# A thirteenth seven-product group in the conv columns, with conv pieces, gate logarithms and gate-column silus at other places

### What is the reference?

```python
h = rms_norm(x, norm_g)
proj = einsum('bsd,dn->bsn', h, w_in)
(aq, ak, av, ai, af, ao, az, bcq, bk, bv, bki, bwi, bz, cqkv, cb, ca, cz) = split(proj)
h_a = mlstm_chunked(aq, ak, av, soft_cap(ai + m_ib), soft_cap(af + m_fb))
...
qkv = silu(causal_depthwise_conv(cqkv, d_conv_w))
q_c, k_c, v_c = split(qkv, 3)
q_c, k_c = l2_normalize(q_c), l2_normalize(k_c)
beta = sigmoid(cb)
g = -exp(d_a_log) * softplus(ca + d_dt_bias)
o_c = gated_delta_chunked(q_c, k_c, v_c, g, beta)
y_c = rms_norm(o_c, d_norm_g) * silu(cz)
...
x = x + einsum('bsm,md->bsd', concat([y_a, y_b, y_c]), w_out)
```

### What does the change do?

The second conv pair gets a seventh seven-group (13 in both pairs, in place of 12), for which a seventh set of operand sums is made; the order of pieces in both pairs is another, and the conv parts and the evacuations of the pairs have other slots. The last two conv parts, of the values, go to slots 115 and 125 (their silus to 147 and 149), and the move and turn of the values go later, in GpSimd's queue and at slot 195. The norms' squares wait for 8 conv parts, not 12. The logarithms of the gates stand one behind the other on ScalarE. The two `cz` blocks are stored without their silu, which `sz` takes later in place. `ce` on ScalarE is `cx`, two to a slot.

```diff
--- before.py
+++ after.py
@@ -105,17 +105,19 @@
 COPY_FROM, COPY_EVERY = 166, 3
 PAIR_KTS = [[4, 5, 6, 7, 8, 15, 9, 14, 10, 0, 11, 1, 12, 2, 13, 3], [15, 8, 4, 5, 9, 6, 10, 7, 11, 0, 12, 1, 13, 2, 14, 3],
             [15, 8, 4, 9, 5, 10, 6, 11, 7, 12, 0, 13, 1, 14, 2, 3]]
-SEVEN = [[0, 1, 2, 3, 4, 5], [0, 1, 2, 3, 4, 5],
+SEVEN = [[0, 1, 2, 3, 4, 5], [0, 1, 2, 3, 4, 5, 6],
          [8, 9, 10, 11, 12, 13], [8, 9, 10, 11, 12, 13, 14], [8, 9, 10, 11, 12, 13, 14]]
 Y_S = [8, 9, 10, 11, 12, 13, 14]
 OUT_PAIRS = range(2, 5)
 CONV_SINGLE = 2
-CONV_ORDER = ["12S1111S11S1122S22S22S1222", "12S11S11S11S11S22S12222222"]
-X_S = [0, 1, 2, 3, 4, 5]
-CONV_SLOTS = [(33, 34, 35), (35, 37, 39), (38, 43, 45), (46, 51, 53), (72, 78, 79), (75, 87, 89),
-              (80, 91, 91), (82, 94, 94), (97, 99, 100), (99, 104, 105), (104, 105, 107), (106, 108, 109)]
+CONV_ORDER = ["1211S11S11S1122S22S22S1222", "12S11S11S11S12S2222S22S12"]
+X_S = [0, 1, 2, 3, 4, 5, 6]
+CONV_SLOTS = [(31, 40, 41), (31, 43, 45), (42, 53, 55), (49, 57, 59), (71, 77, 79), (77, 81, 83),
+              (77, 86, 88), (86, 93, 95), (104, 106, 107), (105, 108, 109), (109, 115, 147), (112, 125, 149)]
 CSQ_FROM = 110
-PAIR_SLOTS = [(59, 60, 62, 63), (88, 89, 89, 97)]
+V_FROM = 195
+PAIR_SLOTS = [(59, 61, 61, 64), (93, 94, 94, 97)]
+SILU_LATER = [W_A + W_B, W_A + W_B + 512]
 S_PIECES = [(8, 10, 11), (9, 18, 23), (12, 25, 28), (17, 26, 30), (18, 34, 42), (25, 40, 44), (46, 47, 54)]
 A_SLOTS = [(1, 4, 10), (7, 11, 18), (22, 27, 30), (34, 36, 41)]
 YD_SLOTS = [40, 43, 53, 62]
@@ -242,12 +244,15 @@
     at = CSQ_FROM
     for i in range(10):
         at = weave(at, [([("csq", i)] if i < 8 else []) + ([("cn", i - 2)] if i > 1 else [])])
+    for i in range(8):
+        woven[at + 1 + i // 2].append(("cx", i))
     g_end = weave(max(at, end("gates", 512) + 2), [(name, 0) for name in ("gt", "g1", "g2", "g3", "g4", "gb")], 2)
     at = max(weave(at + 1, [("ce", i) for i in range(8)]), g_end)
-    weave(g_end + 1, [("vd", 0), ("vd", 1)], 2)
+    weave(V_FROM, [("vd", 0), ("vd", 1)], 2)
     weave(at + 4, [("kn", 0), ("kr", 0), ("kd", 0), ("kx", 0)], 3)
     for u in range(len(UNITS)):
         at = weave(at, [("ca", u), None, ("cg", u), None])
+    weave(at + 1, [("sz", 0), ("sz", 1)], 2)
     at = weave(at + 7, [("cl", i) for i in range(len(LANE_STEPS))])
     at += 11
     at = weave(at, [("ut", 0)])
@@ -1004,17 +1009,6 @@
                 pool.wait_ge(conv_kept, 16 * 4 * M * (j + 1))
                 bring_blocks(conv_stage(j), conv_dram[j % 2], brought[j % 2])
 
-            pool.wait_ge(conv_ready, 12)
-            for hg in range(2):
-                for i in range(4):
-                    pool.dma_start(v_dram[hg].rearrange("a f j i b -> i a (f j) b")[i],
-                                   v_heads(hg)[32 * i:32 * i + 32].rearrange("p (f b) -> p f b", b=32)
-                                   ).then_inc(v_kept, 16)
-                pool.wait_ge(v_kept, 16 * 4 * (hg + 1))
-                for j in range(4):
-                    pool.dma_start(v_heads(hg)[32 * j:32 * j + 32].rearrange("p (f c) -> p f c", c=P),
-                                   v_dram[hg][:, :, j].rearrange("a f i b -> a f (i b)")).then_inc(v_moved[hg], 16)
-
             wait_read(pool, "cn", 7)
             clear_corners(1)
 
@@ -1058,6 +1052,17 @@
                 pool.dma_start(lane_left[lane_part(g)].rearrange("p r c -> p (r c)"),
                                lane_left_dram[:].rearrange("m s k r c -> (m s k) (r c)")
                                ).then_inc(lane_left_loaded, 16)
+            pool.wait_ge(conv_ready, 12)
+            for hg in range(2):
+                for i in range(4):
+                    pool.dma_start(v_dram[hg].rearrange("a f j i b -> i a (f j) b")[i],
+                                   v_heads(hg)[32 * i:32 * i + 32].rearrange("p (f b) -> p f b", b=32)
+                                   ).then_inc(v_kept, 16)
+                pool.wait_ge(v_kept, 16 * 4 * (M + hg + 1))
+                for j in range(4):
+                    pool.dma_start(v_heads(hg)[32 * j:32 * j + 32].rearrange("p (f c) -> p f c", c=P),
+                                   v_dram[hg][:, :, j].rearrange("a f i b -> a f (i b)")).then_inc(v_moved[hg], 16)
+
             pool.wait_ge(v_kept, 16 * 8 * M)
             for j in range(4):
                 pool.dma_start(c_kt[32 * j:32 * j + 32],
@@ -1643,7 +1648,7 @@
                     return
                 act.wait_ge(rstd_ready, 1)
                 act.wait_ge(acc_ready, b + 1)
-                if kind in ("silu", "ao", "az"):
+                if kind in ("ao", "az") or (kind == "silu" and arg not in SILU_LATER):
                     for m in range(M):
 
                         dst = acc[b % 2][m][:] if kind == "az" else y[:, m, arg:arg + 512]
@@ -1666,6 +1671,8 @@
                     if kind == "gates":
                         func(small[:, m, :], src[:, w - G_W:w], ACT.Copy, scale=rstd[:, m:m + 1])
                         dst, src = y[:, m, arg:arg + w - G_W], src[:, 0:w - G_W]
+                    elif kind == "silu":
+                        dst = y[:, m, arg:arg + 512]
                     elif kind == "conv":
                         dst = conv_stage(arg)[:, m, :]
                     elif kind == "cq":
@@ -1691,6 +1698,13 @@
                         step(ins)
                 ins.then_inc(acc_read[b % 2], 1)
 
+            def sz(j, _):
+                arg = SILU_LATER[j]
+                wait_stored(act, "silu", arg)
+                for m in range(M):
+                    z = y[:, m, arg:arg + 512]
+                    func(z, z, ACT.Silu)
+
             def gt(_, use):
                 wait_filled(act, use)
                 act.wait_ge(head_ready, 1)
@@ -1707,12 +1721,12 @@
                 func(rows[:, 3, :], b[0:8, 0:SEQ], ACT.Exp, scale=-1.0).then_inc(g_act, 1)
                 ins = func(rows[:, 2, :], b[0:8, SEQ:2 * SEQ], ACT.Identity, bias=hcol[:, 3:4])
                 done_bank(ins, use + 1)
-                act.wait_ge(emptied[(use + 1) % 4], (use + 1) // 4 + 1)
-                func(rows[:, 1, :], rows[:, 1, :], ACT.Ln, bias=1.0).then_inc(g_act, 1)
 
             def g2(_, use):
+                wait_read(act, "gt", 0, 1)
                 act.wait_ge(g_dve, 1)
                 step(func(rows[:, 4, :], rows[:, 4, :], ACT.Exp, scale=-1.0))
+                func(rows[:, 1, :], rows[:, 1, :], ACT.Ln, bias=1.0)
                 func(rows[:, 4, :], rows[:, 4, :], ACT.Ln, bias=1.0).then_inc(g_act, 1)
 
             def g4(_, use):
@@ -1741,7 +1755,7 @@
                 func(t, t, ACT.Silu).then_inc(conv_ready, 1)
 
             def csq(i, use):
-                act.wait_ge(conv_ready, 12)
+                act.wait_ge(conv_ready, 8)
                 if i >= 2:
                     act.wait_ge(c_sq_lo, i - 1)
                 step(func(c_square(i), cT[:, 2 * i:2 * i + 2, :].rearrange("p c t -> p (c t)"), ACT.Square))
@@ -1753,7 +1767,7 @@
                 wait_filled(act, use)
                 done_bank(func(c_norm(i), bank(use)[:], ACT.Ln, bias=eps[:]), use)
 
-            def ce(i, use):
+            def cx(i, use):
                 wait_read(act, "cn", i)
                 func(c_norm(i), c_norm(i), ACT.Exp, scale=-0.5).then_inc(c_r, 1)
 
@@ -1931,7 +1945,7 @@
                     else:
                         step(ins)
 
-            pieces = dict(csil=csil, xh=xh, evx=evx, evn=evn, sh=sh, evs=evs, evac=evac, gt=gt, g2=g2, g4=g4, gb=gb, conv=conv, csq=csq, cn=cn, ce=ce, ca=ca, cv=cv,
+            pieces = dict(sz=sz, csil=csil, xh=xh, evx=evx, evn=evn, sh=sh, evs=evs, evac=evac, gt=gt, g2=g2, g4=g4, gb=gb, conv=conv, csq=csq, cn=cn, cx=cx, ca=ca, cv=cv,
                           ck=ck, cr=cr, co=co, bn=bn, bt=bt, bkn=bkn, bqn=bqn, bkt=bkt, bsc=bsc,
                           bs=bs, ae=ae, ap=ap, yt=yt)
 
@@ -2169,15 +2183,15 @@
                         step(ins)
 
             def g1(_, use):
-                dve.wait_ge(g_act, 3)
-                step(vec.tensor_scalar(rows[:, 3, :], rows[:, 3, :], 1.0, None, ALU.add))
-                step(vec.reciprocal(rows[:, 3, :], rows[:, 3, :]))
                 wait_read(dve, "gt", 0, 1)
                 vec.scalar_tensor_tensor(rows[:, 4, :], rows[:, 2, :], -1.0, rows[:, 2, :], ALU.mult,
                                          ALU.max).then_inc(g_dve, 1)
+                dve.wait_ge(g_act, 2)
+                step(vec.tensor_scalar(rows[:, 3, :], rows[:, 3, :], 1.0, None, ALU.add))
+                step(vec.reciprocal(rows[:, 3, :], rows[:, 3, :]))
 
             def g3(_, use):
-                dve.wait_ge(g_act, 4)
+                dve.wait_ge(g_act, 3)
 
                 step(vec.scalar_tensor_tensor(rows[:, 2, :], rows[:, 2, :], 0.0, rows[:, 4, :], ALU.max, ALU.add))
                 step(vec.tensor_scalar(rows[:, 4, :], rows[:, 2, :], hcol[:, 6:7], -1.0, ALU.mult, ALU.mult))
```

### Where does the old version spend its time?

The page is one execution under the profiler, slowest core; times in us unless marked ns, Lnnn a source line. Parts: engine busy times, 40 slices in busy tenths (PEclk is TensorE's granted clock), DMA queues, the critical chain, the costliest instruction groups (busy, mean ns, idle before and its releaser), DMA issues.

```text
span 1514.1 us, 19057 instructions
## 1 busy us (share of the span) xinstructions
PE 1509.8 (100%) x6900; PEld 1249.9 (83%) x6900; DVE 1138.6 (75%) x1712; ACT 821.5 (54%) x1100; POOL 367.0 (24%) x612
## 2 busy tenths in 40 slices
PE   9999999999999999999999999999999999999999
PEld 7888888888888887888878888888888888888887
DVE  6889899847769855576579676676557789988894
ACT  6766656587533444554545545544345656555563
POOL 9040131330230040126420254344400112000101
PEclk9999999999999999999999999999999999999999
DMA  9876677976788775558765787798875667696867
GB/s 288 283 238 218 198 250 209 254 225 195 223 252 267 235 221 165 158 184 271 248 203 167 231 248 205 241 277 241 236 244 158 216 217 221 205 263 210 237 228 187
DMA packets 209070, 341.47 MB, mean 226 GB/s; under 512 B 53161, under 2 KB 60632, under 8 KB 208720
## 3 DMA queue, kind: packets, MB, share of 16 engines
q1 hardware_dynamic: 184784, 288.66, 61.2%
q0 software_dynamic: 24144, 51.57, 13.1%
q10 hardware_dynamic: 48, 0.02, 0.0%
HBM read 312.81 MB, written 30.83 MB: 227 GB/s over the span
## 4 chain that ended last, share of the span: by engine, by line
PE 98%; DVE 1%; ACT 0%; issue 0%; DMA 0%; DVEq 0%
PE acc L1289 25%; PE acc L1292 25%; PE acc L1291 25%; PE mix L1292 2%; PE mix L1291 2%; PE mix L1289 2%; PE mix L1305 2%; PE mix L1307 2%; PE mix L1306 2%; PE acc L1305 2%; PE acc L1307 2%; PE acc L1306 2%; PE mix L1398 1%; PE mix L1481 1%; PE mix L1470 0%; PE mix L1391 0%
## 5 line engine op out<-in xcount | busy, mean ns | idle before, releaser
L2021 DVE TENSOR_TENSOR w_lo<-w_raw,w_hi 128x1024 fp32r<-128x1024 f32 (+1 forms) x503 | 604.0, 1216 | 252.8 <-ACT w_hi L1626 247.9
L1626 ACT ACTIVATE w_hi<-w_raw 128x1024 fp32r<-128x1024 f32 (+1 forms) x503 | 522.5, 1049 | 371.8 <-PE acc L1292 277.3
L1289 PE MATMUL acc<-w_hi,op_hi 128*128 128x512 f32 (+1 forms) x1628 | 640.4, 393 | 0.3 <-DVE w_lo L2021 0.3
L1292 PE MATMUL acc<-w_hi,op_lo 128*128 128x512 f32 (+1 forms) x1628 | 633.4, 389 | 0.0
L1291 PE MATMUL acc<-w_lo,op_hi 128*128 128x512 f32 (+1 forms) x1628 | 633.3, 389 | 0.0
L1289 PEld LDWEIGHTS acc<-w_hi,op_hi 128*128 128x128 f32 x1628 | 305.7, 188 | 64.7 <-issue 1.3
L1292 PEld LDWEIGHTS acc<-w_hi,op_lo 128*128 128x128 f32 x1628 | 305.6, 188 | 63.8
L1291 PEld LDWEIGHTS acc<-w_lo,op_hi 128*128 128x128 f32 x1628 | 305.8, 188 | 61.9
L993 POOL DMA_DIRECT2D conv_dram<-y x48 | 30.7, 703 | 165.6 <-DVE y L2112 118.4
L1289 PE MATMUL mix<-w_hi,op_hi 128*128 128x512 f32 (+1 forms) x154 | 59.7, 388 | 0.0
L1291 PE MATMUL mix<-w_lo,op_hi 128*128 128x512 f32 (+1 forms) x154 | 59.7, 388 | 0.0
(11 more groups left out here) (566 smaller groups left out, 1798.8 us busy)
## 6 DMA issues: line engine op xcount, KB each, us to landing
w_raw<-in_w_in_dram SPq DMA_DIRECT2D x367, 512.0 KB, 4.5
w_raw<-in_w_out_dram SPq DMA_DIRECT2D x128, 512.0 KB, 4.7
w_raw<-in_w_in_dram SPq DMA_DIRECT2D x16, 384.0 KB, 3.8
w_raw<-in_a_wuq_dram SPq DMA_DIRECT2D x12, 512.0 KB, 5.8
out_dram<-acc POOLq DMA_DIRECT2D x8, 512.0 KB, 7.0
out_dram<-in_x_dram POOLq DMA_DIRECT2D x7, 512.0 KB, 6.3
conv_dram<-y POOLq DMA_DIRECT2D x48, 64.0 KB, 4.0
y<-conv_dram POOLq DMA_DIRECT2D x48, 64.0 KB, 4.3
```

What stands on the lines that cost most here:

```text
L1289: nc.tensor.matmul(o, hi[:, kt, tok], hv[:, i, n0:n1], start=(kt == (kts if late else blk["kts"])[0]), stop=False)
L1292: last_mm = nc.tensor.matmul(o, lo[:, kt, tok], hv[:, i, n0:n1], start=False, stop=(kt == blk["kts"][-1]))
L1626: func(split_ap(w_hi, c), w_raw[:, c % RAW_BUFS, 0:n], ACT.Copy).then_inc(hi_ready, 1)
L2021: vec.tensor_tensor(split_ap(w_lo, c), w_raw[:, c % RAW_BUFS, 0:n], split_ap(w_hi, c).bitcast(F32), ALU.subtract).then_inc(lo_ready, 1)
```

### How long did it take before?

| | before |
|---|---|
| time, median of 3 | 1514.99 us (1514.9 to 1515.51) |
| profiled execution's own time | 1515.99 us |
| its span | 1514.1 us, 19057 instructions |
| PE busy | 1509.8 us (100%), 6900 matmuls |
| VectorE (DVE) busy | 1138.6 us (75%) |
| ScalarE (ACT) busy | 821.5 us (54%) |
| GpSimd (POOL) busy | 367.0 us (24%) |
| granted TensorE clock | 1.0 |
| HBM | 341.47 MB moved, 227 GB/s over the span |

### What did the forecast say?

The prediction took the matrix engine to bound the kernel everywhere: 1515.0 less 0.7 for fewer matmuls and 0.3 for a returned wait gives 1514.0 us, plus 0.2 for new stalls, 1514.2 us; range 1513.5 to 1516.3 us.

### What happened to the run time?

The kernel needs nearly the same time, 0.13% more.

| | before | after |
|---|---|---|
| time, median | 1515.22 us (1514.27 to 1518.02, 20 runs) | 1517.39 us (1515.68 to 1520.08, 20 runs) |
| ratio, after to before | | 1.0013, 95% interval 1.0007 to 1.0019 |
| profiled execution's own time | 1515.99 us | 1519.85 us |
| its span | 1514.1 us | 1518.1 us |
| VectorE busy | 1138.6 us | 1146.0 us |

The kernel is slower by 0.13%, about 2 us; the prediction was 1514.2 us with 1516.3 us as its upper end. The profiled execution of after took 1519.85 us and is one of the three slowest of the 20, so its span shows a larger loss (4.0 us) than the medians do (2.2 us). What follows is read from that one execution.

What follows compares the result with a forecast made beforehand.

Steps and rivals of the forecast that it cites:

- The matrix engine bounds the kernel: Whole kernel: time comes only from fewer matmuls or a matrix-engine stall; from 184 to 268 us it is busy all 84.00 us.
- One group saves 3 matmuls, 0.7 us: Second conv pair, 184 to 268 us: 21 matmuls replace 24, at 0.226 us each, saving 0.68 us, all on the path.
- The group's added 4.5 us of work on VectorE: Second conv pair, 184 to 268 us: four more half-tile passes, 4.5 us, just fit VectorE's 6.1 us of idle time.
- 0.2 us for all new stalls: Whole kernel: an allowance of 0.2 us for small new stalls, taking the sum from 1514.0 to 1514.2 us.
- The relief of ScalarE gives 0.3 us back: 340 to 364 us: reordered logarithms and later gate-column silus relieve ScalarE, so the matrix engine's 0.3 us wait for w_lo returns.
- The way to the other side: End of second pair: crowded groups exhaust the splits' lead, evacuation comes late, ending near 1518.8 us; chance of slower 0.07.

### Why the prediction missed

The change added a thirteenth seven-product group to the second pair of conv columns and moved conv parts, gate logarithms and silus. The forecast was 1514.2 us, at most 1516.3; it took 1517.39 us against 1515.22. The main cause is a wait of the matrix engine, 2.2 us in the profiled execution, for low parts that VectorE took only after the taps of a conv part.

- **The matrix engine bounds the kernel.** Right: in the profiled execution of the changed kernel, 4.0 us longer in span, the new wait (2.2 us), the low clock behind it (1.7), the longer wait for the low parts of plain pieces (0.2) and 3 fewer matmuls (0.7 back) make up 3.4 us. The rest was not followed.
- **One group saves 3 matmuls, 0.7 us.** Right by the traces: 6897 matmuls against 6900, and with the taps of the seventh conv part put two slots later, the stretch from the first matmul on a sum of operands in this pair to the first matmul of the next block takes 75.48 us (187.56 to 263.04) against 76.17 in the kernel before (188.44 to 264.61), with the clock at full in both. In the times it is not resolved: the ratio is 0.9996 with an interval of 0.9988 to 1.0005.
- **The group's added 4.5 us of work on VectorE go into 84.00 - 77.93 = 6.1 us of idle time, "so it just fits".** This step failed, as a reason for no stall. The volume did fit, and the 4.5 us were not too small (VectorE is busy for 1145.9 us with the group and 1142.6 without it): with the seventh conv part's taps (and its silu) two slots later, all 13 groups run with no wait for their low parts, 1515.17 us. What the sum of busy time could not show is the order within the queue, and the change also gave the conv parts inside the pair other slots, which the sum put at nothing (0.2 us for all new stalls). The main cause of the slowdown is that the taps of the seventh conv part, in slot 86, stand on VectorE between the sums of the sixth group's weights and their low parts. They bring 1.32 us of waiting for ScalarE's copy and 2.45 us of taps, 3.77 us together. Without them the low parts would have come about 1.6 us ahead of their use in that execution, so the matrix engine waited 2.2 us, and its clock then stood at the lower level, which added 1.7 us. Three runs bear this out. Taps moved by two slots: the wait is gone and 2.2 us return. The thirteenth group taken out and the taps left: 1517.19 us, as slow as with it, though the wait was only 1.0 us in its profiled execution of 1516.38 us. The kernel before with 12 groups and one conv part's taps put between sums and low parts: 1519.03 us against 1514.95, with a wait of 2.8 us. The Trainium skill, "PSUM — Partial Sum Buffer", section "Engine vs sequencer instructions", calls the queues of ScalarE, VectorE and GpSimd "strict FIFO"; the trace agrees: VectorE stood 1.32 us for the copy of its next taps, with the low parts behind them.
- **The relief of ScalarE gives 0.3 us back.** This failed too. ScalarE was relieved: from 325 to 372 us it loads its tables 3 times and not 7, 1.28 us each. The Trainium skill, "ScalarE: Activation LUTs", section "What ACT_TABLE_LOAD costs", has about 1283 ns for a load, and the trace shows 1283 ns. But the matrix engine's wait for the low parts of plain pieces near 365 us, the 0.3 us that were to go, grew to 0.5 us. The prediction had put the conv parts of slots 115 and 125 into VectorE's idle time from 268 to 340 us; VectorE took the taps of slot 125 at 354.8 us, ahead of the rest of the gates' chain. With these taps at slot 119, and the seventh part's two slots later, the wait was gone. In the times that is not resolved: 1514.81 us against 1515.17 with the seventh part's taps moved alone.
- **The way to the other side** was named as groups crowded at the end of the pair that use up the lead of VectorE's and ScalarE's work, and a late evacuation, 1518.8 us. Its direction was right and its mechanism was not: the lead was lost one group earlier, at the sixth, and with 12 groups the time was as long as with 13 (1517.19 us).

What stays open is how much each part adds in a usual execution, since executions of one kernel differ by 4 us: from 1515.68 to 1520.08 in the changed kernel, and from 1514.27 to 1518.02 in the one before. Part of it is seen. The mean clock is under 1.0 in 3 of the 20 executions of the changed kernel, and they are its slowest (1518.70, 1519.85 and 1520.08 us); it is 1.0 in the other 17. Also, in the profiled execution of 1519.85 us the sums of the sixth group waited for a piece of weights to land and began at 238.99 us, and in one without the thirteenth group, of 1516.38 us, they did not wait and began at 236.66 us. Whether transfers explain the rest, in the kernel before too, was not tried.

### What carries over to other kernels?

Where an engine prepares work just ahead of the one that bounds the kernel, idle time summed over a stretch does not say that a new piece fits. For each consumer take the time between the end of its preparation and its use (here 1.3 us in the kernel before, and 1.6 to 2.6 us in the changed kernel once the taps are out of the way), and put nothing longer than that between the two halves of a preparation, the waits of the inserted piece included (here 3.8 us). When work is made to fill gaps by slot numbers, look up in the trace at what time the slot is really taken, and at what the engine's next critical output is there.

### What did the runs show of the hardware?

A single wait can cost 1.6 to 1.8 times its length. After waits of 2.16 us (changed kernel) and 2.76 us (one conv part's taps moved in the kernel before), in a matrix engine that had been busy throughout, matmuls of 512 columns started 0.43 us apart and not 0.23 us for about 3 us (granted clock 0.84 from 250 to 256 us and 0.79 from 244 to 250 us); that added 1.7 us each time. After a wait of 1.0 us, in the changed kernel without its thirteenth group, the clock stayed at 1.00.

The length of the wait alone does not decide it. In the kernel before with the thirteenth group alone, two waits stood 12 us apart:

```profile
275.01 0.50 PE L1289 MATMUL acc<-w_hi,op_hi 128*128 128x496 f32 x1 [2.23 <-DVE w_lo L2021]
287.67 0.49 PE L1289 MATMUL acc<-w_hi,op_hi 128*128 128x496 f32 x1 [2.77 <-DVE w_lo L2021]
```

The granted clock was 0.80 from 274 to 278 us and 0.85 from 278 to 284 us behind the shorter one, and 1.00 from 284 to 296 us, behind the longer. Nor does one kernel always show it: with the taps moved in the kernel before, the mean clock was under 1.0 in 6 of 8 executions; in the changed kernel in 3 of 20, and without its thirteenth group in 1 of 11; in the 45 executions of the kernel before that ran beside the experiments, in none. What decides it was not found.
